# In the attention steps, the products of probabilities and values are issued directly behind the scores instead of at the end of the step

## The chip, the cores and the metric

The kernel runs on one core of a Trainium2 chip. The metric is the device time of one launch in microseconds (us), the median of several runs. One TensorE instruction stream (PE) works beside VectorE (DVE), ScalarE (ACT), GpSimd (POOL) and the queue that issues transfers (SP). Each engine runs its own instructions in order and they meet through semaphores.

## The reference

One encoder layer on 2048 tokens of width 1024: a combined input projection, windowed attention (8 heads, 2 key-value heads) beside a bidirectional recurrence, an output projection, then a mixture of 32 experts. The change is in the attention alone:

```
q = rmsnorm(q) * (HEAD_DIM ** -0.5);  k = rmsnorm(k)
# per block of 128 queries, against 3 neighbouring blocks of 128 keys
s = q @ k.T + bias                       # 128 x 384
m = max(max(s), sink)
p = exp(s - m)
denom = sum(p) + exp(sink - m)
o = (p / denom) @ v                      # 128 x 64 per head
```

## The kernel before

Stages follow each other with a barrier between them: the branches of the layer with the attention in their second half (to about 690 us of the span), the output projection with the routing (`mix`), and the experts (`moe`, from about 980 us). The change is in the second half of the first stage.

There `tile_step` is called for each tile of 128 tokens, on every engine, in the order that `attention_schedule` gives: five calls written out, five turns of a loop with two calls each, three more calls. A call for tile t projects q, k and v of tile t (`project_kv`, `project_q`) and does the attention of block b = t - 2. `edge` is b in the calls written out. The last two blocks, 14 and 15, have no projection left beside them.

The attention of a block runs over its 8 heads, called steps i = 0 to 7 below. In one step TensorE works on three heads at once, each at another point of its way:

- scores of head i into `S_ps[i % 2]` (L1473, L1474);
- `probs_T` (L1384): the transposes of the probabilities of head i-2, in three pieces, into the one buffer `PT_ps` (it is `J_ps[2]`). It waits for `probs_ready` (the exponentials) and for `pT_ready` of head i-3, since `PT_ps` must have been copied out;
- `probs_v` (L1395): the products of the turned probabilities and the values of head i-3, into `O_ps`. It waits for `pT_ready` of head i-3. For head 0 it waits for `o_ready` as well: `divide_o` on DVE has read the block before out of `O_ps`, which itself waits for that block's last products (`pv_done`).

`lagged` turns i-2 and i-3 into heads of the block before where i is small. Between these stand the chunks of the projections: `KV_AT` and `Q_AT` put nine small products of k and v in steps 0 and 1, six in step 2, and three to six of q in steps 2 to 6. Step 7 has none. `transpose_q` stands in step 3, `transpose_k` in step 5, `transpose_a` in step 6, and in every second block `sum_squares` in step 1.

On the other engines a step has: on DVE the bias and running maximum of the scores (L1228, `neg_ready`), for even i followed by the copy of `PT_ps` to `pT_buf[0]` (L1153, `pT_ready`); on ACT the exponential (L847, `probs_ready`), for odd i preceded by the copy to `pT_buf[1]` (L795). The rest of each engine's work is spread over the steps: `sum_q` (L1075), `scale_q` (L1083, writes `q_row`), `divide_o` (L1170, at i = 3), scans of the recurrence and more on DVE; `square_q` (L749, behind the copy of step 7), squares for the recurrence (L880, L690, step 6 of odd blocks) and more on ACT.

Of the kernel before, what the change touches and what calls it, by code (L numbers as in the profile page):

```python
# [78 lines left out]
def wait(eng, sem, n):  # L79

    if not isinstance(n, int) or n > 0:
        eng.wait_ge(sem, n)
# [22 lines left out]
def stage_branches(nc, io, scr, keep, w_tail_raw, w_lo_tail, w_out_raw, w_out_in):  # L105
# [4 lines left out]
    with ctx:  # L110
# [248 lines left out]
        def lru_work(s, edge):  # L359


            even, odd = s.parity == 0, s.parity == 1
            first = odd and edge not in (-1, NT - 1)
            second = even and edge != -2
            third = odd and edge != -1
            fourth = even and (edge is None or edge >= 2)
            return first, second, third, fourth

        def earlier(edge, n):

            return edge is None or edge >= n

        def lagged(b, i, n, edge):

            if i >= n:
                return b, i - n, edge
            return b - 1, i - n + HEADS, edge if edge is None else edge - 1

        def key_range(edge):

            return P if edge == 0 else 0, KEYS - P if edge == NT - 1 else KEYS
# [910 lines left out]
        def _(pe):  # L1292
# [16 lines left out]
            def gate_products(m, j):  # L1309

                if m == 0 and j == 0:
                    pe.wait_ge(gates_in, 16 * 8)
                    pe.wait_ge(bias_masked, 2)
                pe.wait_ge(conv_done, LC * m + j + 1)
                for d, read in enumerate((gates_f, gates_b)):
                    if m or j:
                        pe.wait_ge(read, 2 * (LC * m + j))
                    for k in range(2):
                        last = nc.tensor.matmul(S_ps[d][:, k * GRP:(k + 1) * GRP], gates[:, 2 * d + k, j, :], xc[:, j, :],
                                                start=True, stop=True)  # L1320
                    last.then_inc(gate_mm, 1)
# [49 lines left out]
            def transpose_k(t):  # L1371
                wait(pe, k_scaled, t + 1)
                wait(pe, qT_ready, t)
                for g in range(GROUPS_KV):
                    last = nc.tensor.transpose(kT_view[:, g, :], k_row[:, g, :, :].rearrange("p a d -> p (a d)"),
                                               ident[:, :])
                last.then_inc(k_turned, 1)
# [9 lines left out]
            def probs_v(b, h, edge):  # L1387
                c0, c1 = key_range(edge)
                g = h // QPK
                wait(pe, pT_ready, 8 * b + h + 1)  # L1390
                if h == 0:
                    wait(pe, o_ready, b)
                for c in range(c0 // P, c1 // P):
                    at = (b - 1 + c) * KW + g * HD
                    last = nc.tensor.matmul(O_ps[:, h * HD:(h + 1) * HD], pT_buf[h % 2][:, c, :],  # L1395
                                            v_all[:, at:at + HD] if isinstance(b, int) else v_all[:, bass.ds(at, HD)],
                                            start=c == c0 // P, stop=c == c1 // P - 1)
                last.then_inc(pv_done, 1)
# [14 lines left out]
            def tile_step(s, proj, attn, edge):  # L1413
                t, par = s.t, s.parity
                b = t - 2
                c0, c1 = key_range(edge)
                k0 = (b - 1) * P
                first, second, third, fourth = lru_work(s, edge)
                prev, prev2 = earlier(edge, 1), earlier(edge, 2)
                prev_q = edge != NT - 1  # L1420
                h_hi, h_lo = (h_part[0][i][:, par, :, :] for i in range(2))

                def project_q(start, end):
                    if start == 0:
                        wait(pe, h_in[par], 32 * (s.half + 1))
                        wait(pe, q_scaled, t)
                    for c in range(start, end):
                        if edge == -2 and c == 0:
                            pe.wait_ge(q_ready, DC)
                            pe.wait_ge(q_hi_in, 16)  # L1430
                        nc.tensor.matmul(Q_ps[:, :], h_hi[:, c, :], q_hi[:, c, :], start=c == 0, stop=False)
                        nc.tensor.matmul(Q_ps[:, :], h_hi[:, c, :], q_lo[:, c, :], start=False, stop=False)
                        last = nc.tensor.matmul(Q_ps[:, :], h_lo[:, c, :], q_hi[:, c, :], start=False, stop=c == DC - 1)
                    if end == DC:
                        last.then_inc(q_mm, 1)

                def project_kv(start, end):
                    if start == 0:
                        wait(pe, h_in[par], 32 * (s.half + 1))
                        wait(pe, k_scaled, t)  # L1440
                        wait(pe, v_ready, t)
                    for c in range(start, end):
                        if edge == -2:
                            pe.wait_ge(kv_ready, c + 1)
                        nc.tensor.matmul(KV_ps, h_hi[:, c, :], kv_hi[:, c, :], start=c == 0, stop=False)
                        nc.tensor.matmul(KV_ps, h_hi[:, c, :], kv_lo[:, c, :], start=False, stop=False)
                        last = nc.tensor.matmul(KV_ps, h_lo[:, c, :], kv_hi[:, c, :], start=False, stop=c == DC - 1)
                    if end == DC:
                        last.then_inc(kv_mm, 1)

                if edge == -2:
                    project_kv(0, DC)
                    gate_products(NGRP - 1, 0)
                    project_q(0, DC)
                    transpose_k(t)
                    gate_products(NGRP - 1, 1)
                    transpose_q(t, 0, 0)
                    return
                if edge == -1:
                    project_kv(0, DC)  # L1460
                    gate_products(NGRP - 1, 2)
                    project_q(0, DC)
                    gate_products(NGRP - 1, 3)
                    transpose_k(t)
                    return
                for i in range(HEADS):
                    if i == 0:
                        wait(pe, qT_ready, b + 1)
                        wait(pe, kT_ready, b + 2 if edge != NT - 1 else b + 1)
                        wait(pe, v_ready, b + 2 if edge != NT - 1 else b + 1)  # L1470
                    wait(pe, neg_ready, 8 * b + i - 1)
                    keys = slice(k0 + c0, k0 + c1) if isinstance(k0, int) else bass.ds(k0 + c0, c1 - c0)
                    nc.tensor.matmul(S_ps[i % 2][:, c0:c1], qT_hi[par][:, i, :], kT[:, i // QPK, keys], start=True, stop=False)  # L1473
                    nc.tensor.matmul(S_ps[i % 2][:, c0:c1], qT_lo[par][:, i, :], kT[:, i // QPK, keys],  # L1474
                                     start=False, stop=True).then_inc(scores_done, 1)
                    if i >= 2 or prev:
                        probs_T(*lagged(b, i, 2, edge))
                    if proj and KV_AT[i + 1] > KV_AT[i]:
                        project_kv(KV_AT[i], KV_AT[i + 1])
                    if i == 3 and prev_q:  # L1480
                        transpose_q(t - 1, b, s.half)
                    if proj and Q_AT[i + 1] > Q_AT[i]:
                        project_q(Q_AT[i], Q_AT[i + 1])
                    if i == 1 and fourth:
                        wait(pe, kT_ready, t if edge != NT - 2 else NT)
                        sum_squares(s.half - 2)
                    if i == 6 and prev:
                        transpose_a(b - 1)
                    if i == 5 and proj:
                        transpose_k(t)  # L1490
                    if i >= 3 or prev:
                        probs_v(*lagged(b, i, 3, edge))

            attention_schedule(pe, tile_step)
            last_edge = NT - 1
            probs_T(NT - 1, 6, last_edge)
# [1027 lines left out]
```

## Time and profile before

| | |
|---|---|
| median of 3 runs | 1859.91 us (1855.04 to 1862.21) |
| profiled execution | 1860.72 us, its span 1859.1 us |
| PE busy | 1724.3 us, 93% of the span |
| DVE busy | 1126.6 us, 61% |
| ACT busy | 1029.4 us, 55% |

The span is the time from the first to the last recorded instruction; the 1.6 us between it and the execution's own time lie around it. Busy times of PE come from modelled ends of pipelined products, so the distance between two starts is the better measure of what an instruction costs.

### The profile page before, as it was taken

The numbers are of one execution on the slowest core, as the hardware profiler recorded it, in microseconds if no ns is written. First come the engines' busy times: TensorE is split into PE (matmuls) and PEld (weight loads), VectorE is DVE, ScalarE is ACT, GpSimd is POOL, SyncE is SP. The second block draws the span as 40 slices with busy tenths as digits, with TensorE's granted clock in tenths as the row PEclk, the third lists the DMA queues.
The fourth block names the chain that finished last, engine by engine and source line by source line (L and its number), as shares of the span: only waits on it lengthen the run. The fifth ranks groups of instructions, "written<-read, shape, count | busy, mean of one in ns | idle before, by whom it ended". The sixth has DMA issues, their size and how long they took to land. (4 is left out here: it accounts for less than half of the span.)

```text
span 1859.1 us, 32463 instructions
## 1 busy us (share of the span) xinstructions
PE 1724.3 (93%) x10647; PEld 1539.3 (83%) x10648; DVE 1126.6 (61%) x1816; ACT 1029.4 (55%) x1630; POOL 364.3 (20%) x446
## 2 busy tenths in 40 slices
PE   6999996799999969999809999999999999999997
PEld 5999995698888868888708888888888888888886
DVE  4565653777777763233536775989758566554561
ACT  3577765777767751111124665878657565544551
POOL 1000001122222221000352222212222222222221
PEclk9999997899999969999859999999999999999999
DMA  8444445444444347556257977999969878675651
GB/s 293 164 165 190 157 157 149 148 145 147 145 142 145 126 147 228 194 181 208 109 149 267 362 275 266 363 381 386 358 203 338 276 259 285 231 246 197 209 162 29
DMA packets 117432, 398.69 MB, mean 214 GB/s; under 512 B 18104, under 2 KB 44176, under 8 KB 92784
## 3 DMA queue, kind: packets, MB, share of 16 engines
q1 hardware_dynamic: 100296, 355.00, 52.0%
q0 software_dynamic: 16960, 42.92, 9.4%
q8 instruction: 34, 0.56, 0.1%
q14 instruction: 22, 0.18, 0.0%
q10 hardware_dynamic: 120, 0.03, 0.0%
HBM read 311.59 MB, written 95.99 MB: 219 GB/s over the span
## 5 line engine op out<-in xcount | busy, mean ns | idle before, releaser
L2296 DVE TENSOR_TENSOR ring_w_lo<-ring_raw,ring_w_hi 128x1024 fp32r<-128x1024 f32 x380 | 447.3, 1218 | 105.8 <-ACT ring_w_hi L2247 105.6
L2247 ACT CAST ring_w_hi<-ring_raw 128x1024 fp32r<-128x1024 f32 x372 | 372.6, 1050 | 14.3 <-PE moe_G_ps L2369 9.9
L2365 PE MATMUL moe_U_ps<-ring_w_hi,moe_x_hi 128*128 128x256 f32 x752 | 215.4, 286 | 0.0
L2369 PE MATMUL moe_U_ps<-ring_w_hi,moe_x_lo 128*128 128x256 f32 x752 | 211.9, 282 | 0.0
L2368 PE MATMUL moe_U_ps<-ring_w_lo,moe_x_hi 128*128 128x256 f32 x752 | 211.8, 282 | 0.0
L1340 PE MATMUL J_ps<-h_area,w_hi 128*128 128x256 f32 x512 | 153.1, 299 | 4.0 <-DVE h_area L906 2.6
L2365 PE MATMUL moe_G_ps<-ring_w_hi,moe_x_hi 128*128 128x512 f32 x376 | 149.6, 398 | 2.4 <-DVE moe_x_lo L2301 2.4
L2365 PE MATMUL moe_Y_ps<-ring_w_hi,moe_h_hi 128*128 128x512 f32 x376 | 151.9, 404 | 0.0
L2369 PE MATMUL moe_Y_ps<-ring_w_hi,moe_h_lo 128*128 128x512 f32 x376 | 149.8, 398 | 0.0
L2368 PE MATMUL moe_G_ps<-ring_w_lo,moe_x_hi 128*128 128x512 f32 x376 | 149.3, 397 | 0.0
L2369 PE MATMUL moe_G_ps<-ring_w_hi,moe_x_lo 128*128 128x512 f32 x376 | 149.2, 397 | 0.0
L2368 PE MATMUL moe_Y_ps<-ring_w_lo,moe_h_hi 128*128 128x512 f32 x376 | 148.2, 394 | 0.0
L1341 PE MATMUL J_ps<-h_area,w_hi 128*128 128x256 f32 x512 | 145.8, 285 | 0.0
L2365 PEld LDWEIGHTS moe_U_ps<-ring_w_hi,moe_x_hi 128*128 128x128 f32 x752 | 142.3, 189 | 2.0
L2256 ACT CAST moe_h_hi<-moe_H_ps 128x256 fp32r<-128x256 f32 x94 | 35.1, 373 | 196.6 <-PE moe_H_ps L2387 196.6
L2368 PEld LDWEIGHTS moe_U_ps<-ring_w_lo,moe_x_hi 128*128 128x128 f32 x752 | 141.7, 188 | 2.3
L2369 PEld LDWEIGHTS moe_U_ps<-ring_w_hi,moe_x_lo 128*128 128x128 f32 x752 | 141.8, 188 | 0.0
L2187 POOL DMA_INDIRECT out<-moe_y_row,moe_add_row x49 | 80.5, 1642 | 175.7 <-ACT moe_y_row L2278 169.7
L847 ACT ACTIVATE att_buf<-att_buf,neg_max 128x384 f32<-128x384 f32 (+1 forms) x128 | 77.1, 602 | 61.3 <-DVE neg_max L1228 59.7
L1228 DVE CUSTOM_DVE_ANT_0 att_buf<-S_ps,bias,neg_sink 128x384 f32<-128x384 f32 (+1 forms) x128 | 76.4, 597 | 55.7 <-PE S_ps L1474 51.0
L1340 PEld LDWEIGHTS J_ps<-h_area,w_hi 128*128 128x128 f32 x512 | 98.6, 193 | 8.7 <-DVE h_area L906 4.6
L2278 ACT ACTIVATE moe_y_row<-moe_Y_ps,moe_add_row 128x1024 f32<-128x1024 f32 x47 | 52.6, 1119 | 93.7 <-PE moe_Y_ps L2369 93.7
(313 smaller groups left out, 4144.7 us busy)
## 6 DMA issues: line engine op xcount, KB each, us to landing
ring_raw<-in_w_gate SPq DMA_DIRECT2D x64, 1024.0 KB, 7.5
ring_raw<-in_w_up SPq DMA_DIRECT2D x64, 1024.0 KB, 7.5
ring_raw<-in_w_down SPq DMA_DIRECT2D x64, 1024.0 KB, 9.5
x_in<-in_x SPq DMA_DIRECT2D x16, 512.0 KB, 3.9
s_h_hi<-h_area SPq DMA_DIRECT2D x16, 512.0 KB, 2.7
s_h_lo<-h_area SPq DMA_DIRECT2D x16, 512.0 KB, 3.6
h_area<-s_h_hi SPq DMA_DIRECT2D x16, 512.0 KB, 5.5
h_area<-s_h_lo SPq DMA_DIRECT2D x16, 512.0 KB, 6.3
```

What stands on the lines that cost most here:

```text
L847: nc.scalar.activation(p_buf[i % 4][:, c0:c1], p_buf[i % 4][:, c0:c1], ACT.Exp, bias=neg_max[par][:, i:i + 1], scale=-1.0, accum_out=exp_s ...
L1228: nc.vector.tensor_tensor_reduce(out=p_buf[i % 4][:, c0:c1], in0=S_ps[i % 2][:, c0:c1], in1=bias[:, i, c0:c1], scale=1.0, scalar=neg_sink[ ...
L1340: nc.tensor.matmul(branch_ps[jj], w_hi[:, c, cols], hi, start=c == 0, stop=False)
L1341: nc.tensor.matmul(branch_ps[jj], w_hi[:, c, cols], lo, start=False, stop=False)
L2187: nc.gpsimd.indirect_dma_start(out=out, out_offset=bass.IndirectOffsetOnAxis(ap=add_row[1][:, 2:3], axis=0), in_=y_row[:, :], in_offset=No ...
L2247: nc.scalar.copy(w_hi[:, n, :], raw[:, n, :]).then_inc(w_hi_ready, 1)
L2256: nc.scalar.copy(h_hi[:, 2 * half:2 * half + 2, :], H_ps[half]).then_inc(h_hi_ready, 1)
L2278: nc.scalar.activation(y_row[:, :], Y_ps[:, :], ACT.Copy, scale=add_row[1][:, 1:2].bitcast(F32)).then_inc(y_ready, 1)
L2296: nc.vector.tensor_tensor(w_lo[:, n, :], raw[:, n, :], w_hi[:, n, :], ALU.subtract).then_inc(w_ready, 1)
L2365: leading = nc.tensor.matmul(out, hi, w_hi[:, slot, cols], start=first, stop=False)
L2368: nc.tensor.matmul(out, hi, w_lo[:, slot, cols], start=False, stop=False)
L2369: return nc.tensor.matmul(out, lo, w_hi[:, slot, cols], start=False, stop=last)
```

## The change

`probs_v` moves within the step: from the end, behind the projections and the transposes, to directly behind the scores and ahead of `probs_T`. Its arguments and waits stay as they were. Nothing else is changed, on any engine.

```
                     nc.tensor.matmul(S_ps[i % 2][:, c0:c1], qT_lo[par][:, i, :], kT[:, i // QPK, keys],
                                      start=False, stop=True).then_inc(scores_done, 1)
+                    if i >= 3 or prev:
+                        probs_v(*lagged(b, i, 3, edge))
                     if i >= 2 or prev:
                         probs_T(*lagged(b, i, 2, edge))
...
                     if i == 5 and proj:
                         transpose_k(t)
-                    if i >= 3 or prev:
-                        probs_v(*lagged(b, i, 3, edge))
```

TensorE's order at the end of block 1 and the start of block 2, before (S_ps rows are scores, L1384 the transposes of probabilities, L1395 the products with the values; the first row is the end of step 6):

```order
L1359 MATMUL T_ps<-ident,o_row 128x128 x4
L1395 MATMUL J_ps<-x_in,att_buf 128x64 x3
L1473 MATMUL S_ps<-w_lo_tail,qT_hi 128x384
L1474 MATMUL S_ps<-w_lo_tail,qT_lo 128x384
L1384 MATMUL J_ps<-ident,att_buf 128x128 x3
L1395 MATMUL J_ps<-x_in,att_buf 128x64 x3
L1473 MATMUL S_ps<-w_lo_tail,qT_hi 128x384
L1474 MATMUL S_ps<-w_lo_tail,qT_lo 128x384
L1384 MATMUL J_ps<-ident,att_buf 128x128 x3
```

The same place on TensorE in the changed kernel:

```order
L1359 MATMUL T_ps<-ident,o_row 128x128 x4
L1473 MATMUL S_ps<-w_lo_tail,qT_hi 128x384
L1474 MATMUL S_ps<-w_lo_tail,qT_lo 128x384
L1395 MATMUL J_ps<-x_in,att_buf 128x64 x3
L1384 MATMUL J_ps<-ident,att_buf 128x128 x3
L1473 MATMUL S_ps<-w_lo_tail,qT_hi 128x384
L1474 MATMUL S_ps<-w_lo_tail,qT_lo 128x384
L1395 MATMUL J_ps<-x_in,att_buf 128x64 x3
L1384 MATMUL J_ps<-ident,att_buf 128x128 x3
```

The transposes of step 7 now stand directly ahead of the next block's first scores; the products of three pieces that stood between them have moved ahead of the transposes.

TensorE at the end of step 2 and the start of step 3, before (L1431 to L1433 are the first chunk of q's projection, L1368 the transposes of the q of the tile before):

```order
L1431 MATMUL J_ps<-h_area 128x512
L1432 MATMUL J_ps<-qkv_lo,h_area 128x512
L1433 MATMUL J_ps<-h_area 128x512
L1395 MATMUL J_ps<-x_in,att_buf 128x64 x3
L1473 MATMUL S_ps<-w_lo_tail,qT_hi 128x384
L1474 MATMUL S_ps<-w_lo_tail,qT_lo 128x384
L1384 MATMUL J_ps<-ident,att_buf 128x128 x3
L1368 MATMUL T_ps<-ident,q_row 128x128 x8
```

And in the changed kernel:

```order
L1431 MATMUL J_ps<-h_area 128x512
L1432 MATMUL J_ps<-qkv_lo,h_area 128x512
L1433 MATMUL J_ps<-h_area 128x512
L1473 MATMUL S_ps<-w_lo_tail,qT_hi 128x384
L1474 MATMUL S_ps<-w_lo_tail,qT_lo 128x384
L1395 MATMUL J_ps<-x_in,att_buf 128x64 x3
L1384 MATMUL J_ps<-ident,att_buf 128x128 x3
L1368 MATMUL T_ps<-ident,q_row 128x128 x8
```

The products of step 2 (head 7 of the block before) have left the place behind the projection, and those of step 3 (head 0 of this block) now follow the scores at once.

## Rows read from the trace of the kernel before

**Rows 1.** The page: busy time, share of the span and instructions of TensorE.
```profile
PE 1724.3 (93%) x10647; PEld 1539.3 (83%) x10648; DVE 1126.6 (61%) x1816; ACT 1029.4 (55%) x1630; POOL 364.3 (20%) x446
```

**Rows 2.** Windows: blocks 2 to 13, then blocks 14 and 15 with the tail.
```profile
core 0: us, PE busy (x) PEld busy (x) DVE busy (x) ACT busy (x) POOL busy (x), PEclk, DMA share, GB/s
372.17:642.47 270.30, 264.46 (x1898) 241.52 (x1898) 209.10 (x492) 192.20 (x452) 62.74 (x48) 1.00 0.40 136
642.47:686.00 43.53, 36.36 (x227) 33.40 (x227) 31.60 (x79) 26.18 (x67) 8.04 (x6) 0.78 0.51 182
```

**Rows 3.** TensorE in time (start, us long): block 10's step 7 to block 11's step 3.
```profile
574.50 0.49 PE L1384 MATMUL J_ps<-ident,att_buf 128*128 128x128 f32 x3
574.82 0.78 PE L1395 MATMUL J_ps<-x_in,att_buf 128*128 x6
575.41 0.42 PE L1473 MATMUL S_ps<-w_lo_tail,qT_hi 128*128 x1
...
575.85 0.49 PE L1384 MATMUL J_ps<-ident,att_buf 128*128 128x128 f32 x3
...
577.82 0.42 PE L1473 MATMUL S_ps<-w_lo_tail,qT_hi 128*128 x1
...
579.08 0.52 PE L1384 MATMUL J_ps<-ident,att_buf 128*128 128x128 f32 x3 [0.65 <-DVE att_buf L1153]
...
581.08 0.42 PE L1473 MATMUL S_ps<-w_lo_tail,qT_hi 128*128 x1
...
582.87 0.47 PE L1431 MATMUL J_ps<-h_area 128*128 128x512 f32 x1 [0.16 <-DVE q_row L1083]
...
584.23 0.42 PE L1473 MATMUL S_ps<-w_lo_tail,qT_hi 128*128 x1
```

**Rows 4.** ScalarE at the same place: the copy of step 7 and `square_q`.
```profile
575.02 0.48 ACT L795 COPY att_buf<-J_ps 128x384 f32<-128x384 f32 x1 [1.25 <-PE J_ps L1384]
575.40 0.60 ACT L749 ACTIVATE q_sq<-J_ps 128x512 f32<-128x512 f32 x1
```

**Rows 5.** VectorE at the same place.
```profile
576.32 0.68 DVE L1075 TENSOR_REDUCE q_sum<-q_sq 128x8 f32<-128x512 f32 x1
...
578.38 0.55 DVE L1153 COPY att_buf<-J_ps 128x384 f32<-128x384 f32 x1
...
583.17 0.55 DVE L1153 COPY att_buf<-J_ps 128x384 f32<-128x384 f32 x1
584.46 0.69 DVE L1170 TENSOR_TENSOR o_row<-J_ps,rdenom 128x512 f32<-128x512 f32 x1 [0.73 <-PE J_ps L1395]
```

**Rows 6.** TensorE: block 11's step 7 into block 12.
```profile
596.45 0.49 PE L1384 MATMUL J_ps<-ident,att_buf 128*128 128x128 f32 x3
```

**Rows 7.** ScalarE at the same place: the recurrence's squares, then the copy.
```profile
596.58 1.04 ACT L690 ACTIVATE u_t<-a_t 128x1024 f32<-128x1024 f32 x1
597.53 0.46 ACT L795 COPY att_buf<-J_ps 128x384 f32<-128x384 f32 x1
```

**Rows 8.** TensorE: block 0's steps 2 to 4, where one step has no products with values.
```profile
336.08 0.40 PE L1433 MATMUL J_ps<-h_area 128*128 128x512 f32 x1
336.31 0.28 PE L1473 MATMUL S_ps<-w_lo_tail,qT_hi 128*128 128x256 f32 x1
336.43 0.28 PE L1474 MATMUL S_ps<-w_lo_tail,qT_lo 128*128 128x256 f32 x1
...
339.39 0.36 PE L1473 MATMUL S_ps<-w_lo_tail,qT_hi 128*128 128x256 f32 x1
339.59 0.28 PE L1474 MATMUL S_ps<-w_lo_tail,qT_lo 128*128 128x256 f32 x1
```

**Rows 9.** TensorE: behind the last block's step 7.
```profile
678.62 0.41 PE L1384 MATMUL J_ps<-ident,att_buf 128*128 128x128 f32 x2 [0.16 <-ACT att_buf L795]
...
679.26 1.95 PE L1406 MATMUL T_ps<-ones,x_pad 128*128 128x64 f32 x16
681.04 0.39 PE L1384 MATMUL J_ps<-ident,att_buf 128*128 128x128 f32 x2
...
685.74 0.48 PE L1359 MATMUL T_ps<-ident,o_row 128*128 128x128 f32 x1 [3.19 <-DVE o_row L1180]
```

**Rows 10.** VectorE in block 12's step 3.
```profile
607.65 0.69 DVE L1170 TENSOR_TENSOR o_row<-J_ps,rdenom 128x512 f32<-128x512 f32 x1 [0.95 <-PE J_ps L1395]
```

**Rows 11.** TensorE in block 12's step 3: the scores of that step.
```profile
607.43 0.42 PE L1473 MATMUL S_ps<-w_lo_tail,qT_hi 128*128 x1
```

More of the change, by code:

```diff
@@ L1475, in tile_step @@
                                      start=False, stop=True).then_inc(scores_done, 1)
+                    if i >= 3 or prev:
+                        probs_v(*lagged(b, i, 3, edge))
                     if i >= 2 or prev:
@@ L1490, in tile_step @@
                         transpose_k(t)
-                    if i >= 3 or prev:
-                        probs_v(*lagged(b, i, 3, edge))
             attention_schedule(pe, tile_step)
```

## The prediction

> **What bounds the kernel now.** I read the page first. TensorE is busy for 93% of the span, VectorE for 61%, ScalarE for 55% [rows 1]. Then I looked at the windows of the attention alone. In blocks 2 to 13, which have projections beside them, TensorE is busy for 264.46 of 270.30 us at the full clock, so only 5.84 us are idle, and this stretch is TensorE's own work. In blocks 14 and 15 and the tail it is busy for 36.36 of 43.53 us, at 0.78 of its clock [rows 2]: there the other engines set much of the time. The change touches only these two stretches. The stages behind them get the same instructions in the same order, so what is lost or won must show before 686 us. Last I read the engines in order of time across two borders of blocks, because step 7 is the only step without a projection and the waits gather behind it.
>
> **What the change does to dependencies.** In the same step `probs_v` of head i-3 and `probs_T` of head i-2 wait for the same copy of `PT_ps`, that of head i-3. Now the transposes meet this wait directly behind the scores; after the change the products meet it there. So no wait on a copy is new by its place. What is new: (a) the products' run stands ahead of the transposes, so every transpose, and every copy that it feeds, comes one run of products later in its step; (b) the products of head 0 also wait for `divide_o`, and meet that wait right behind the scores of step 3 instead of at the step's end; (c) the neighbours of the products on TensorE are others.
>
> **(c), the neighbours.** Where scores follow q's projection, the second score product starts 0.12 us behind the first (336.31 to 336.43). Where they follow products with values, it is 0.20 us (339.39 to 339.59) [rows 8]. So scores behind `probs_v` cost 0.08 us more. Against this, a run of six halves of `probs_v` takes 0.59 us ahead of scores (574.82 to 575.41) [rows 3], while sixteen of the same shape ahead of transposes take 1.78 us (679.26 to 681.04), 0.111 each [rows 9]. With a first half of some 0.06, six ahead of transposes are then 0.06 + 5 x 0.111 = 0.62 us, 0.03 more. The trace has no `probs_v` directly ahead of `probs_T`; the sums of squares in rows 9 are the nearest, being products of 64 columns in the same type. I take a saving of 0.08 - 0.03 = 0.05 us per step. Bounds: 0.08 if the new neighbour costs nothing, and if products ahead of transposes cost one more piece of 0.11 us, a loss of 0.03. There are 16 x 8 = 128 steps, so (c) by itself is -6.4 us, between -10 and +4.
>
> The rows show a weight load hidden behind a running product, since scores get cheaper by the kind of product ahead of them. The Trainium skill says otherwise: "TensorE: Matmul & The Clock Gate", in the list of what overlaps and what doesn't, has a weight load overlap with products in flight only when it goes to another row group, and all of these use the full array. By that rule the neighbour would not matter and (c) would be 0; the sum below would come out some 3 us higher. The page, where loads are busy for 1539.3 us beside products busy for 1724.3, within a span of 1859.1 us [rows 1], speaks for the rows.
>
> **(a) at a border into an odd block (10 to 11).** Now the transposes of step 7 start at 574.50 and end at 574.99 [rows 3], and ScalarE's copy starts 0.03 later, at 575.02 [rows 4]. With 0.62 us of products ahead of them they end at 575.61 and the copy runs from 575.64 to 576.12. TensorE reaches the products of the next step at 575.41 + 0.44 = 575.85 (scores to transposes, 575.41 to 575.85 [rows 3]) and waits some 0.3 us. Is it paid? Behind the copy on ScalarE stands `square_q`: now at 575.40, done at 576.00; then done at 576.62. VectorE's `q_sum` starts at 576.32 [rows 5]; it would start at about 576.65, 0.33 late, and what follows on VectorE and GpSimd is late with it: the next copy, 578.38 to 578.71, and so the release of TensorE in step 1 from 579.08 to 579.41. TensorE has a wait here already (0.65 us idle [rows 3]), so the 0.3 us of step 0 falls into it and is not paid twice. Scores of step 2 then start at 579.41 + 2.00 - 0.05 = 581.36, against 581.08.
>
> In step 2 the first q chunk waits for `q_row` until 582.87, 0.16 us idle. With the shift of 0.33 it is free at 583.20. But the products of step 2 now stand ahead of it: TensorE arrives 1.63 + 0.62 = 2.25 us behind the scores (582.87 - 581.08 is 1.79, less the 0.16), at 583.61. The wait is gone, covered by work that stood behind it. From there to the scores of step 3 it was 1.36 us; without the products (0.59) and at the cheaper neighbour it is 0.72, so they start at 584.33 instead of 584.23. The border costs +0.10 us.
>
> **(b), head 0.** TensorE would reach the products of head 0 at 584.33 + 0.44 = 584.77. `divide_o` now waits 0.73 us idle for the last products of the block before [rows 5]; those move forward by more than a microsecond, so it will start when VectorE is free: behind the copy, which starts at 583.17 + 0.33 = 583.50 and ends at 584.05, then 0.69 us, done at 584.74. TensorE sees a VectorE copy some 0.15 us after its end (578.38 + 0.55 = 578.93 to 579.08), so it goes on at 584.89: +0.12 us. In even blocks `divide_o` idles for 0.95 us now, and starts at 607.65 [rows 10]; with that gone it is done at 607.65 - 0.95 + 0.69 = 607.39 or a little later, while TensorE gets to head 0 only at 607.43 + 0.44 = 607.87 [rows 11]. So no wait there.
>
> **(a) at a border into an even block (11 to 12).** The transposes of step 7 start at 596.45 and would end at 596.45 + 0.62 + 0.49 = 597.56 [rows 6]. ScalarE is held by the squares of the recurrence (start 596.58, 1.04 us long) and starts the copy at 597.53 [rows 7]. So the copy is late by 0.03 to 0.06 us at most, and this chain starts from step 6's scores, not from step 7. Cost 0, but what step 6 and 7, 0 and 1 save in TensorE time is swallowed by the chain.
>
> **Sum for a pair of blocks.** Odd border +0.10; head 0 +0.12; steps 4 to 6 of the odd block 3 x -0.05 = -0.15; even border 0; scores of steps 2 to 7 in the even block 6 x -0.05 = -0.30. Together -0.23 us, and six pairs in blocks 2 to 13: -1.4 us. Blocks 0 and 1 have few products yet or wait for other things: 0.
>
> **Blocks 14 and 15 and the tail.** Here no projection hides the copy. A copy on ScalarE is done 0.24 + 0.03 + 0.48 + 0.05 = 0.80 us behind the start of the next scores (0.24 is what of the transposes lies behind that start), TensorE needs it after 0.44: a wait of 0.36 us in a step; on VectorE 0.5. If all 16 steps paid 0.43, +7 us. But half of these steps wait for VectorE now, and the new wait falls into those; in most of block 15 the clock is low, and the scores that cover the copy take longer. I take 0.1 us per step, nearer to the odd border's 0.10 than to 0.43: +1.6. Behind step 7 the transposes of head 6, which wait 0.16 us for a copy now [rows 9], lose the products ahead of them as cover, but those products stand before the preceding transposes instead; the 3.19 us wait for `o_row` that ends the stage moves along with the last products. I set +0.4. Bounds 0 and +7.5.
>
> Total: -1.4 + 1.6 + 0.4 = +0.6 us on the profiled execution's 1860.72. The median of the runs shown is 0.8 us lower than that execution, so I forecast 1860.5 us: no change that can be measured. About 0.5%, 9.3 us, is what a measurement of this kernel tells from no change.
>
> **Rivals.**
> *The waits disappear (faster).* If the shifted copies are taken in stride, the 5.84 us of idle time in rows 2 go and the 6.4 us of (c) are kept: -12, 1848 us. For it: in step 2 the moved products really cover a wait. Against it: at both borders the chain on ScalarE and VectorE sets the time and does not get shorter. Chance 0.05.
> *Head 0 waits for `divide_o` in every block (slower).* It decides if `divide_o` does not move forward, for example because VectorE takes other work first. Its end plus 0.15 is now 584.46 + 0.69 + 0.15 = 585.30 and 608.49; TensorE would stand from 584.77 and 607.87: 0.5 to 0.6 us per block, 15 blocks, +9, and with the total about 1870 us. It begins to count when `divide_o` is late by over 0.3 us in even blocks. Against it: the profile names the products as its releaser. Chance 0.06.
> *Copies late in the blocks without projection, and products dearer ahead of transposes.* +7.5 for the tail and +4 for (c) instead of -1.4: 1871 us. Chance 0.05 in full; half of it gives 1866, within the bound.
> *Nothing happens because both orders meet the same wait.* This is my forecast in another form; 1860.
>
> **Chances and range.** No measurable change 0.84, faster by over 0.5% 0.05, slower by over 0.5% 0.11 (the two slow rivals). The range takes in half of each bound and the spread of the runs: 1853 to 1868 us.
>
> **What would show it.** Right: TensorE's first products of step 0 in odd blocks follow a wait for ScalarE's copy (L795) of 0.3 us; the wait in step 1 now stands ahead of L1395; the wait of L1431 for `q_row` is gone; L1395 in step 3 of odd blocks waits 0.1 us for L1170; second scores 0.05 to 0.08 us closer behind the first. Blocks 2 to 13 take 269 us instead of 270.3. Wrong: waits ahead of L1395 in steps 2 to 6, a longer run of products, scores as dear as before, or a throttled clock that begins before block 14 ends. A shift of the low-clock stretch behind 642 us by itself could move the end by 2 to 3 us either way, without any of my steps being at fault.

## The result, and the profile after

| | kernel before | changed kernel |
|---|---|---|
| median of 6 runs each | 1860.31 us | 1866.97 us |
| ratio after to before | | 1.0042, 95% interval 1.0021 to 1.0062 |
| profiled execution | 1860.72 us (span 1859.1) | 1874.84 us (span 1873.2) |

The change makes the kernel slower by 0.42%, some 7.8 us by the ratio (the two medians lie 6.7 us apart). That is clear of noise, though inside the 0.5% that I had called unmeasurable. The profiled execution of the changed kernel is the slowest of its six, so I took a second one, `e1_again` below (1867.94 us), and read both.

The windows place the loss. Kernel before, cut at the first scores of blocks 0, 2, 14 and 15 and at the first product of the next stage (columns as in [rows 2]; the second of its rows is blocks 2 to 13, in [rows 2]):

```profile
320.48:372.17 51.69, 41.11 (x249) 37.14 (x249) 33.74 (x77) 38.96 (x88) 8.71 (x6) 0.85 0.41 142
...
642.47:662.31 19.84, 16.09 (x118) 14.10 (x118) 16.86 (x38) 13.93 (x31) 2.49 (x3) 0.95 0.82 292
662.31:695.97 33.66, 21.13 (x114) 19.76 (x113) 17.88 (x46) 16.19 (x41) 8.46 (x5) 0.60 0.28 99
```

The changed kernel, cut at the same instructions:

```profile
321.32:376.81 55.49, 43.16 (x248) 39.00 (x249) 33.67 (x76) 39.06 (x87) 8.66 (x6) 0.78 0.38 132
376.81:646.98 270.17, 262.84 (x1899) 239.58 (x1898) 210.46 (x493) 190.24 (x451) 62.72 (x48) 1.00 0.41 136
646.98:666.23 19.25, 15.26 (x119) 13.13 (x118) 16.57 (x38) 13.78 (x30) 2.19 (x2) 1.00 0.82 301
666.23:706.98 40.75, 25.94 (x116) 23.03 (x114) 18.87 (x49) 16.41 (x42) 8.73 (x5) 0.51 0.23 82
```

Blocks 2 to 13, twelve of the sixteen, take 270.17 us instead of 270.30: even. Blocks 0 and 1 take 3.8 us more, at 0.78 of the clock instead of 0.85. Block 15 and the way to the next stage take 7.1 us more, at 0.51 instead of 0.60. So the loss stands at the ends, and in these two executions TensorE was granted less clock where it stands. These windows hold 10.2 of the 14.1 us between the two spans. Another 3.2 us lie between the first product of the output projection and the first of the experts (283.99 us before, 287.23 after), and 0.8 us ahead of block 0. The instructions there are the same, and what makes that difference is open.

The border from block 10 to block 11 on TensorE of the changed kernel, to be laid beside [rows 3] (start, length, engine, line; step 7's scores are the first row):

```profile
578.71 0.42 PE L1473 MATMUL S_ps<-w_lo_tail,qT_hi 128*128 x1
...
579.14 0.78 PE L1395 MATMUL J_ps<-x_in,att_buf 128*128 x6
579.76 0.50 PE L1384 MATMUL J_ps<-ident,att_buf 128*128 128x128 f32 x3
580.01 0.42 PE L1473 MATMUL S_ps<-w_lo_tail,qT_hi 128*128 x1
...
580.94 0.88 PE L1395 MATMUL J_ps<-x_in,att_buf 128*128 x6 [0.33 <-ACT att_buf L795]
...
583.98 0.88 PE L1395 MATMUL J_ps<-x_in,att_buf 128*128 x6 [0.41 <-DVE att_buf L1153]
...
586.10 0.34 PE L1473 MATMUL S_ps<-w_lo_tail,qT_hi 128*128 x1
...
586.45 0.78 PE L1395 MATMUL J_ps<-x_in,att_buf 128*128 x6
...
588.11 0.39 PE L1431 MATMUL J_ps<-h_area 128*128 128x512 f32 x1
...
588.80 0.34 PE L1473 MATMUL S_ps<-w_lo_tail,qT_hi 128*128 x1
589.55 0.85 PE L1395 MATMUL J_ps<-x_in,att_buf 128*128 x6 [0.24 <-DVE o_row L1170]
```

In the kernel before, step 7's scores, the instruction ahead of the first row of [rows 3] but one:

```profile
574.06 0.42 PE L1473 MATMUL S_ps<-w_lo_tail,qT_hi 128*128 x1
```

ScalarE and VectorE of the changed kernel at the same place ([rows 4] and [rows 5] before):

```profile
580.29 0.48 ACT L795 COPY att_buf<-J_ps 128x384 f32<-128x384 f32 x1 [1.74 <-PE J_ps L1384]
```

```profile
581.30 0.69 DVE L1075 TENSOR_REDUCE q_sum<-q_sq 128x8 f32<-128x512 f32 x1
...
588.63 0.68 DVE L1170 TENSOR_TENSOR o_row<-J_ps,rdenom 128x512 f32<-128x512 f32 x1
```

The reader sees each forecast wait in its place: the products of step 0 wait for ScalarE's copy (580.94), those of step 1 for VectorE's (583.98), L1431 has no wait for `q_row` any more, and in step 3 the products of head 0 wait for `divide_o` (589.55). One wait was not forecast. Over blocks 2 to 13, from 376.81 to 646.98, TensorE waits as follows (line and what it waited for, total us, times, longest):

```profile
PE J_ps L1395 <- ACT att_buf L795: 3.7, 12, 0.3
PE J_ps L1395 <- DVE o_row L1170: 1.8, 6, 0.5
```

The wait for `divide_o` comes once in a pair of blocks, as forecast. The one for ScalarE's copy comes twice, so at the even border too.

### The profile page after: what moved, and what is told of

It reads as the page before. It is cut to its first block and busy times, and to the rows that moved or that the text cites. A ratio compares the mean times of both kernels' runs of the same rounds, so it can differ in the third digit from the quotient of the medians.

```text
span 1873.2 us, 32473 instructions
## 1 busy us (share of the span) xinstructions
PE 1728.3 (92%) x10647; PEld 1541.1 (82%) x10648; DVE 1128.4 (60%) x1816; ACT 1026.9 (55%) x1630; POOL 368.5 (20%) x446
## 5 line engine op out<-in xcount | busy, mean ns | idle before, releaser
L1395 PEld LDWEIGHTS J_ps<-x_in,att_buf 128*128 128x128 f32 x736 | 102.8, 202 | 30.6 <-DVE att_buf L1153 15.2
L1395 PE MATMUL J_ps<-x_in,att_buf 128*128 (+1 forms) x736 | 106.8, 283 | 16.3 <-DVE att_buf L1153 6.8
L2187 POOL DMA_INDIRECT out<-moe_y_row,moe_add_row x49 | 85.0, 1734 | 172.0 <-ACT moe_y_row L2278 163.8
```

The source lines that it names most:

```text
L2187: nc.gpsimd.indirect_dma_start(out=out, out_offset=bass.IndirectOffsetOnAxis(ap=add_row[1][:, 2:3], axis=0), in_=y_row[:, :], in_offset=No ...
```

## The experiments

All but `e1_again` and `e8_old_fill` choose by block and step where the products go directly behind the scores. They differ in one condition, called C here, and the edit is shown against the kernel before:

```
+                    if (i >= 3 or prev) and C:
+                        probs_v(*lagged(b, i, 3, edge))
                     if i >= 2 or prev:
                         probs_T(*lagged(b, i, 2, edge))
...
-                    if i >= 3 or prev:
+                    if (i >= 3 or prev) and not C:
                         probs_v(*lagged(b, i, 3, edge))
```

Ratios are to the kernel before, measured beside each group. Its median was 1863.72 us beside e1 to e4, 1862.79 beside e5 to e8 and 1863.39 beside e9 to e12.

**e1_again**, the changed kernel unaltered.

> The changed kernel once more, unaltered, for a second profile and more times. Theory E (the loss sits at the ends: in blocks 0 and 1 and from block 14 on, where waits of TensorE are followed by longer stretches at the low clock, while blocks 2 to 13 are even): 1864 to 1869 us; in the new profile blocks 2 to 13 take 270 us again within 0.3, and the low-clock stretches behind block 14 are longer than before's 17.1 + 17.1 us, though not always 44. Theory M (the loss sits in the waits inside blocks 2 to 13, which the first profile happened to hide): the time is the same, but blocks 2 to 13 take 274 us or more. Theory N (one unlucky chip or execution): 1860 to 1862 us.

Measured: 1869.73 us, ratio 1.0043 (1.0027 to 1.0059). Its windows:

```profile
320.97:372.75 51.78, 40.97 (x248) 36.73 (x249) 33.49 (x76) 38.85 (x87) 8.71 (x6) 0.81 0.41 141
372.75:642.84 270.09, 262.88 (x1900) 239.67 (x1898) 210.40 (x493) 190.34 (x451) 62.77 (x48) 1.00 0.41 136
...
662.09:701.66 39.57, 23.36 (x115) 20.64 (x113) 18.84 (x49) 16.46 (x42) 8.74 (x5) 0.58 0.24 85
```

Theories M and N fall. Blocks 2 to 13 are even again, and the end is long again. Blocks 0 and 1 show no loss in this execution, so that part comes and goes. The end takes 39.57 us at a mean clock of 0.58, where the kernel before has 33.66 at 0.60: the mean over the whole end does not tell the two apart. It is taken apart by steps further down.

**e2_mid**, `C = edge is None or 2 <= edge <= 13`.

> The products go directly behind the scores in blocks 2 to 13 only; blocks 0, 1, 14 and 15 have the old order. Theory E: no loss, 1859 to 1861 us, with blocks 2 to 13 at 270.2 us in the profile. Theory M: all of the loss, 1866 us or more.

Measured: 1863.39 us, ratio 1.0005 (0.9990 to 1.0020).

```profile
374.35:644.07 269.72, 262.69 (x1898) 239.59 (x1898) 209.88 (x491) 190.10 (x451) 62.79 (x48) 1.00 0.40 137
```

**e3_tail**, `C = edge is not None and edge >= 14`.

> The new order in blocks 14 and 15 only, old order elsewhere. Theory E: most of the loss, +4 to +6 us (1864 to 1866), with a low-clock stretch behind block 14 that is longer than before's. Theory M: no loss.

Measured: 1869.45 us, ratio 1.0029 (1.0020 to 1.0039). The rows are block 14, and block 15 to the next stage:

```profile
645.04:663.97 18.93, 15.16 (x119) 13.14 (x118) 16.07 (x36) 13.57 (x30) 2.19 (x2) 1.00 0.87 306
663.97:703.58 39.61, 23.36 (x115) 20.64 (x113) 18.86 (x49) 16.51 (x42) 8.75 (x5) 0.58 0.24 86
```

The waits of TensorE from block 14 to the next stage in this kernel (engine, line and what it waited for, total us, times, longest):

```profile
PE J_ps L1395 <- DVE att_buf L1153: 4.2, 4, 1.7
...
PE J_ps L1395 <- DVE o_row L1170: 1.8, 2, 1.1
PE J_ps L1395 <- ACT att_buf L795: 0.9, 3, 0.3
```

Two blocks of sixteen carry two thirds of the loss. The two long waits for VectorE's copy, 1.28 us in block 14's step 7 and 1.67 us in block 15's step 1, stand in the old order as well, in front of the transposes (0.70 and 2.24 us in e4_head's profile). Block 14 itself is not longer (18.93 us against 18.99 in e4_head, which has the old order and the full clock there, and 19.84 in the kernel before). Block 15 is. Of the two waits for `divide_o`, one is in block 14 (1.06 us) and one in block 15 (0.78 us).

**e4_head**, `C = edge is not None and edge <= 1`.

> The new order in blocks 0 and 1 only, old order elsewhere. Theory E: +1 to +3 us (1861 to 1863), with TensorE at the low clock for some 10 us in block 1, where before it was 3.4. Theory M: no loss.

Measured: 1866.29 us, ratio 1.0014 (1.0003 to 1.0025).

```profile
321.41:376.85 55.44, 43.15 (x248) 38.98 (x249) 33.66 (x76) 39.05 (x87) 8.67 (x6) 0.78 0.37 132
...
666.46:700.06 33.60, 18.45 (x114) 17.30 (x113) 18.53 (x48) 16.05 (x42) 8.74 (x5) 0.71 0.27 97
```

The same 3.8 us and the same 0.78 of the clock as in the first profile. The three parts add up: 0.05 + 0.29 + 0.14 = 0.48%, against 0.43% for the whole.

**e5_no_head0**, `C = (edge is None or 2 <= edge <= 13) and i != 3`.

> As e2_mid (new order in blocks 2 to 13), but step 3, whose products are those of head 0 and wait for divide_o, keeps the old order. Theory D (that wait, 0.42 us per odd block against the old order's step 3, is what ate the forecast gain): blocks 2 to 13 take 267 to 268 us instead of 269.7 to 270.2, step 3 of odd blocks falls from 4.02 to 3.6 us. Rival (the time of a pair of blocks is set by VectorE's and GpSimd's chain, so that a wait taken away comes back a step later): still 269.7 us or more.

Measured: 1859.61 us, ratio 0.9981 (0.9971 to 0.9990).

```profile
374.48:641.51 267.03, 261.69 (x1898) 240.36 (x1898) 209.94 (x491) 190.94 (x451) 62.77 (x48) 1.00 0.42 138
660.84:693.76 32.92, 17.47 (x114) 16.02 (x114) 18.65 (x49) 16.27 (x42) 8.73 (x5) 0.74 0.29 103
```

As forecast by theory D: 2.7 us less than in e2_mid. The wait for `divide_o` is a cost of its own and did not come back elsewhere. (The ratios lie 0.24% apart, 4.5 us, but each is uncertain by 0.1% or more.)

**e6_inner**, `C = (edge is None or 2 <= edge <= 13) and i in (1, 2, 4, 5, 6)`.

> New order in blocks 2 to 13 in steps 1, 2, 4, 5 and 6 only; steps 7, 0 and 3 keep the old order, so neither the copy of step 7 nor divide_o is needed earlier than before. If both waits (0.3 us by the copy at the odd border, 0.4 us by divide_o) are what the new order costs inside, and the cheaper scores and the covered wait for q_row are what it gives: odd blocks 0.5 us and even blocks 0.2 us shorter than the old order's, blocks 2 to 13 at 266 us, and 1859.5 us where the kernel before has 1863.7, ratio 0.998. Rival (the chain sets the time): 269 us or more, ratio 1.000.

Measured: 1857.78 us, ratio 0.9970 (0.9959 to 0.9981), faster than both kernels.

```profile
374.85:641.20 266.35, 260.97 (x1898) 240.81 (x1898) 209.51 (x491) 190.82 (x451) 62.73 (x48) 1.00 0.41 138
...
660.23:691.32 31.09, 14.98 (x115) 13.04 (x114) 18.65 (x49) 16.24 (x42) 8.73 (x5) 0.82 0.29 107
```

In blocks 2 to 13 that is 3.95 us less than before. The ratio says 0.30%, 5.6 us. The end is shorter too, 31.09 us at 0.82 instead of 33.66 at 0.60, though block 15 has the old order in both. Three profiles with products moved in blocks 2 to 13 and not behind (e2, e5, e6) have 31.09 to 32.92 us there, three with the old order in all of blocks 2 to 15 (before, e4, e11) 33.47 to 33.66. Whether that belongs to the change in the middle or is chance is open.

**e7_tail_fill**, e3_tail with added products that nothing reads. **e8_old_fill**, the kernel before with the same.

```
+                    if edge == NT - 1 or edge == NT - 2 and i >= 4:
+                        for part in (qT_hi, qT_lo):
+                            nc.tensor.matmul(Q_ps[:, c0:c1], part[par][:, i, :], kT[:, i // QPK, keys], start=True, stop=True)
```

> As e3_tail (new order in blocks 14 and 15 only), with two added products per step that nothing reads (both score products once more, into the free buffer of q's projection) behind the scores in steps 4 to 7 of block 14 and in all of block 15. It adds work. Theory C (the loss of e3_tail is the low clock, which stays on because TensorE stands waiting for the copies in each step; filled waits bring the clock back): no stretch at the low clock in block 15 or one shorter than 20 us, first product of the next stage 3 to 5 us earlier behind the start of block 14 than in e3_tail, time 1864 us or less. Rival W (the loss is the waits themselves, the clock falls anyway): 1869 us or more, as the added products cost 0.3 us in 12 steps, with the low stretch as long as in e3_tail, 37 us.

> The kernel before, with the same added products in blocks 14 and 15. Theory C: 3 us shorter at best, because the 17 us stretch at the low clock in block 15 goes and the one behind it stays, or begins later; 1861 us. Rival W: 3 us longer than before, 1867 us.

Measured: e7 1866.59 us, ratio 1.0015 (1.0005 to 1.0025); e8 1861.85 us, ratio 0.9997 (0.9985 to 1.0010). Block 15 to the next stage, e7 and then e8:

```profile
663.20:697.91 34.71, 19.62 (x131) 17.63 (x129) 18.69 (x49) 16.40 (x42) 8.75 (x5) 0.73 0.26 95
```

```profile
664.44:695.78 31.34, 16.21 (x131) 14.90 (x130) 18.70 (x49) 16.20 (x42) 8.74 (x5) 0.81 0.30 107
```

More work, less time: with sixteen products more in the window (and eight in block 14), e7's end is 4.9 us shorter than e3's, at 0.73 of the clock instead of 0.58. That speaks for theory C. My time for e7 (1864 or less) was missed. Of the 4.9 us only some 2.6 show in the ratio (0.14% of 1863), and the intervals of e3 and e7 overlap (1.0020 to 1.0039, 1.0005 to 1.0025). Where the rest went is open: in e7's profile the next stage took 286.7 us to the first product of the experts and in e3's 283.9, though it began at the low clock in both. Rival W is out for e8: it was not slower. It was not clearly faster either.

**e9_inner_everywhere**, `C = i in (1, 2, 4, 5, 6)`.

> The selection of e6_inner (steps 1, 2, 4, 5 and 6 new; 7, 0 and 3 old) in all blocks, also 0, 1, 14 and 15. Theory C (where no projection stands behind the transposes, the products must wait for the copy in every step, and this keeps the clock low): blocks 14 and 15 lose again as in e3_tail, 3 to 5 us against e6_inner, ratio 1.000 against the kernel before. Rival B (only the border steps 7 and 0 and head 0 are harmful anywhere): the same as e6_inner, ratio 0.997.

Measured: 1862.45 us, ratio 0.9997 (0.9988 to 1.0007); against e6's 0.9970 a loss of 0.27%, as theory C had it. In the profiles 3.6 of these 5.0 us stand in block 15 and behind (34.64 us against 31.09). e9 also moves products in blocks 0 and 1, so its time alone does not separate the two ends; this one profile shows no loss at the head (51.83 us).

```profile
373.02:639.41 266.39, 260.99 (x1899) 240.77 (x1898) 209.94 (x493) 190.86 (x451) 62.74 (x48) 1.00 0.41 138
...
658.43:693.07 34.64, 19.35 (x114) 16.99 (x113) 18.83 (x49) 16.17 (x42) 8.74 (x5) 0.69 0.27 95
```

**e10_inner_fill**, e6_inner with the added products of e8.

> e6_inner with the added products of e8_old_fill in blocks 14 and 15 (old order there). Theory C: the same as e6_inner or up to 1 us faster, since the old order's low-clock stretch in block 15 shows up in some executions only; ratio 0.9965 to 0.997. Rival W: 2 to 3 us slower than e6_inner, 0.998.

Measured: 1857.54 us, ratio 0.9965 (0.9952 to 0.9978), no different from e6_inner. Rival W is out here too, but the filling buys nothing where the old order stands.

**e11_head_inner**, `C = edge is not None and edge <= 1 and i in (1, 2, 4, 5, 6)`.

> New order in blocks 0 and 1 only, and there in steps 1, 2, 4, 5 and 6 only. If the loss of e4_head (ratio 1.0014) comes from the waits at the border of blocks 0 and 1 (steps 7 and 0), which stand ahead of the low clock from 353 us on: none of it is left, 1.000, blocks 0 and 1 at 51.9 us and the low clock in block 1 at 3.4 us. If it comes from anywhere in these blocks: 1.0014 again, 55.4 us.

Measured: 1862.92 us, ratio 0.9998 (0.9983 to 1.0013), yet its profile shows the loss:

```profile
322.43:378.09 55.66, 42.98 (x248) 39.18 (x249) 33.72 (x76) 39.33 (x87) 8.67 (x6) 0.81 0.37 132
...
667.43:700.90 33.47, 18.46 (x114) 17.32 (x113) 18.52 (x48) 16.05 (x42) 8.72 (x5) 0.71 0.27 98
```

Inconclusive. The 3.8 us appear in some executions of kernels that change blocks 0 and 1 and not in others (profiles: first, e4 and e11 yes; e1 and e9 no), and not in any of the nine profiles with the old order there.

**e12_last_block**, `C = edge is not None and edge == 15`.

> New order in block 15 only. Theory C with the loss made in block 15 itself, where the waits for the copies follow each other without other work: ratio 1.002 to 1.003 as in e3_tail, low clock for some 37 us from 667 us on. If the waits of block 14 bring the clock down and block 15 only suffers it: ratio 1.000 to 1.001, with the low clock shorter than 20 us at a time.

Measured: 1869.00 us, ratio 1.0035 (1.0022 to 1.0048).

```profile
663.02:700.12 37.10, 22.75 (x115) 20.11 (x114) 18.11 (x47) 16.05 (x41) 8.48 (x5) 0.59 0.26 90
```

Block 15 alone loses as much as blocks 14 and 15 together in e3_tail. The low clock came in two stretches, not in one of 37 us as I had written; together they are 30 us ((1 - 0.59) x 2 x 37.10), 33 in e3.

## Why the prediction was wrong

The time, 1866.97 us, is within the range given, but I forecast no change and a slowing by 0.42% is measured. Step by step:

- **(c), the neighbours: right behind projections.** Six halves of products ahead of transposes take 0.62 us (579.14 to 579.76), as worked out. Scores behind a projection reach the next instruction in 0.35 us (586.10 to 586.45) against 0.44 [rows 3]; net of the 0.03 for the longer run that is 0.06 us. But it holds only where a projection stands ahead: the scores of steps 6 and 7, behind 128x128 transposes, still take 0.43 us (578.71 to 579.14 in step 7), so (c), and the sum for a pair of blocks, counted the saving in too many steps. In the kernel before, the weight load of step 3's scores in block 0 starts at 336.08, while L1433 is still running (336.08, 0.40 us long [rows 8]):

```profile
336.08 0.19 PEld L1473 LDWEIGHTS S_ps<-w_lo_tail,qT_hi 128*128 128x128 f32 x1
```

The rule of the Trainium skill ("TensorE: Matmul & The Clock Gate", what overlaps and what doesn't) has a weight load overlap with running products only when it goes to another row group. That row and the 0.09 us decide against it for these products.
- **(a), the borders: mechanism right at the odd one.** Scores of step 7 to `q_sum`: 2.59 us (578.71 to 581.30) against 2.26 (574.06 to 576.32), the 0.33 us that were forecast. Scores of step 7 to scores of step 3: 10.09 us against 10.17, so -0.08 instead of +0.10. The wait for `q_row` is gone, covered by the moved products. The wait in step 0 is longer than the 0.3 us I said, 0.49 by the same working (580.94 less 580.01 + 0.44), because TensorE goes on 0.17 us after ScalarE's copy ends (580.29 + 0.48 to 580.94), not 0.05, a term for which I had no row. It fell into the later wait all the same. At the even border I had the copy late by 0.03 to 0.06 us and no cost; there too the products of step 0 wait 0.3 us for it: twelve such waits stand in six pairs of blocks.
- **(b), head 0: right in kind, too small.** TensorE is ready at 588.80 + 0.35 = 589.15 and goes on at 589.55, 0.40 us instead of 0.12: it arrives 0.09 us sooner behind its scores than I had it, `divide_o` ends 0.51 us behind them (589.31) instead of 0.41, and TensorE goes on 0.24 us after it, not 0.15. No such wait in even blocks, as forecast. e5 prices the new order of step 3 at 2.7 us over blocks 2 to 13, of which my sum had 6 x 0.12 = 0.7.
- **Blocks 2 to 13:** -1.4 forecast, -0.13 and -0.21 in the two profiles, -0.6 in e2's. Head 0, mis-sized by 2 us, covers the difference.
- **Blocks 14 and 15 and the tail: the step that failed.** I set +1.6 us for the copies (0.1 per step) and +0.4 behind step 7. e3 measures 0.29%, 5.4 us (3.7 to 7.3), and e12 shows that block 15 alone is enough. Here is block 15 cut at the scores of its steps 0, 2 and 7 and at the end of its last products. Kernel before, then the changed kernel:

```profile
662.31:667.22 4.91, 4.91 (x24) 4.67 (x24) 4.70 (x11) 2.89 (x9) 4.44 (x2) 0.50 0.10 40
667.22:677.35 10.13, 10.13 (x49) 9.79 (x48) 6.31 (x20) 6.30 (x20) 0.56 (x1) 0.50 0.09 34
677.35:682.55 5.20, 4.97 (x42) 4.59 (x41) 2.07 (x8) 2.34 (x7) 0.00 (x0) 1.00 0.83 303
```

```profile
666.23:672.00 5.77, 4.92 (x25) 4.42 (x24) 5.59 (x13) 2.47 (x7) 4.72 (x2) 0.56 0.08 29
672.00:684.17 12.17, 11.09 (x48) 9.65 (x47) 5.73 (x19) 6.79 (x22) 0.56 (x1) 0.50 0.08 30
684.17:693.53 9.36, 8.80 (x42) 8.24 (x40) 2.71 (x9) 2.47 (x7) 0.00 (x0) 0.50 0.47 169
```

Steps 2 to 6 and then step 7 to the last products, of e3 and of e7:

```profile
668.88:680.69 11.81, 10.54 (x49) 9.19 (x47) 6.39 (x21) 6.79 (x22) 1.07 (x2) 0.55 0.12 46
680.69:690.04 9.35, 8.80 (x42) 8.24 (x40) 2.70 (x9) 2.47 (x7) 0.00 (x0) 0.50 0.47 169
```

```profile
668.11:678.39 10.28, 9.83 (x60) 9.17 (x58) 5.79 (x18) 5.82 (x19) 1.08 (x2) 0.67 0.14 53
678.39:684.45 6.06, 5.29 (x45) 4.78 (x43) 3.23 (x12) 3.42 (x10) 0.00 (x0) 1.00 0.68 245
```

  - *Steps 2 to 6, at the low clock in both:* 12.17 us against 10.13, so 2.0 us for the order itself, 0.4 per step where I had 0.1. My ground for the small term, that scores at the low clock take long enough to cover the copy, did not hold. A part I had not counted at all: in step 3 the products of head 0 wait 0.78 us for `divide_o` here too, and I had priced (b) in blocks 2 to 13 only.
  - *Step 7 to the last products:* nearly the same instructions take 9.36 us at the low clock, 5.20 at the full one. e1 and e3 have 9.35 at the low one. The six profiles with the old order in block 15 and nothing added (before, e2, e4, e5, e6, e11) have 5.20 to 6.05 us, at a clock of 0.99 or more. These 3.3 to 4.2 us are the clock, and the largest part of the loss. I had left it out of the sum and named it only as a shift "without any of my steps being at fault".
  - *Steps 0 and 1:* +0.9 us, but e4, with the old order in block 15, has the same 5.77 us and e3 has 4.91, so this comes with the execution. Behind the last products both kernels need some 13.4 us more to the next stage, with almost no work on TensorE.

  What keeps the clock low is shown less firmly. In the kernel before TensorE is busy in all of the 10.13 us at the low clock, and then the clock rises. In the changed kernel it is busy for 11.09 of 12.17 us and the clock stays low; with the waits filled, in e7, for 9.83 of 10.28, and the clock rises in step 5. That fits waits that keep the clock low. It rests on single profiles, and not every execution is alike: e12, with all of block 15 in the new order, had the full clock back before its last products.
- **Blocks 0 and 1:** 0 forecast, 0.14%, 2.6 us (0.6 to 4.7) in e4, in the shape of an occasional 3.8 us. The low clock goes with it in block 1, where it holds for 10.2 us in the first profile and in e4's, 6.8 in e11's, and 3.3 to 3.5 in the eleven profiles without the loss. Over both blocks the mean clock does not show it: 0.81 in e1 with 51.78 us and 0.81 in e11 with 55.66. e11 has the loss in its profile although steps 7 and 0 keep the old order, so the waits at the border are not needed for it. What brings it on in one execution and not the next is not shown.
- **The rivals:** "waits disappear" did not happen. `divide_o` in every block did not happen, but its smaller form in odd blocks did. The one for the tail had the right place and, with half of it giving 1866, nearly the right size. But its 7.5 us were waits in every step, where the runs show 2 us of waits and 3.3 to 4.2 us of clock: the nearness is partly luck.

## What to carry to other kernels

When an order change puts a consumer directly behind a wait, read each stretch by what work stands between producer and consumer: with projections there the new order gained 4 us in twelve blocks (e6_inner, in the steps where nothing else was waited for), without them it lost more than that in one. In block 15 waits of a few tenths of a us cost 2 us themselves and went with 3.3 to 4.2 us more behind them, at the low clock. So price such a stretch at both clocks, with that difference in the sum and not among the disturbances. Compare stretches at the same clock before giving a difference to the order. Choose the order per step, not per kernel: e6_inner moves the products in five of eight steps and twelve of sixteen blocks, and none here is clearly faster.

## What was unexpected of the hardware

The same tail of instructions, from block 15's first scores to the next stage, took from 31.09 us at a granted clock of 0.82 to 40.75 us at 0.51. The order of two short runs of instructions is a part of that: without added products it took 31.09 to 33.66 us with the old order in block 15 and 37.10 to 40.75 with the new. The execution is another, since kernels with the same block 15 differ by some 2.5 us. Adding sixteen products that nothing reads shortened it from 39.61 to 34.71 us. At the low level (1.2 GHz, a granted clock of 0.50) the same run on TensorE takes nearly twice as long as at the high one (2.4 GHz): the kernel before shows the same run of six halves at the low one, 1.14 us from its start to the next scores, where it is 0.59 at the high one [rows 3]:

```profile
661.17 1.38 PE L1395 MATMUL J_ps<-x_in,att_buf 128*128 128x64 f32 x6
662.31 0.56 PE L1473 MATMUL S_ps<-w_lo_tail,qT_hi 128*128 128x256 f32 x1
```
